# Three edits to a hybrid decoder layer on eight cores: values behind keys in the first retention steps, the last first-norm tiles two items earlier, and the samples' down product on halves of the array's columns

## The chip, the cores and the metric

The kernel runs on the 8 NeuronCores of one Trainium2 chip, two dies of four cores. Every core runs the same program on its own share of the data, without exchange between cores. The metric is the device time in microseconds of the slowest core, the median of several runs. In the profile PE is TensorE's matmul, PEld its weight load, DVE VectorE, ACT ScalarE, POOL GpSimd, SP SyncE (here only a queue of transfers).

## The reference

One layer: a first RMS norm, one projection to seven blocks (three for a gated convolution, then queries, keys, values and gates of an eight-head retention), an output projection with residual, a second norm, a gated feed-forward part with residual, and a final norm.

```python
xn = _rmsnorm(x, norm1_g)
b_gate, c_gate, h, q, k, v, g = jnp.split(xn @ w_in, cuts, axis=-1)
u = c_gate * h                                  # causal convolution of width 3 over u
conv_out = b_gate * conv
# retention in chunks of 128: rope(q), rope(k), decayed scores, state carried over chunks
ret_out = silu(g) * group_norm(o) * ret_norm_g
x = x + jnp.concatenate([conv_out, ret_out], axis=-1) @ w_out
xn = _rmsnorm(x, norm2_g)
x = x + (jax.nn.silu(xn @ w_gate) * (xn @ w_up)) @ w_down      # D_FF = 2816
y = _rmsnorm(x, final_norm_g)
```

There are 8 prompt sequences of 16 meta and 2048 own tokens, and 128 running sequences of 4 new tokens. A core holds one prompt sequence (tile 0 of 16 meta rows, tiles 1 to 16 of 128 rows) and 16 running sequences (tile 17, 64 rows, the "samples").

## The kernel before

All data stays on the chip between the stages. The order on each engine is written out by hand, one program function for each engine (`sync_prog`, `pool_prog`, `pe_prog`, `act_prog`, `dve_prog`); engines and transfers meet at semaphores, and a wait stops everything behind it on its engine.

Stage 1 is the first norm and the convolution. The norm of a tile goes ACT (square with a sum, line 979), POOL (reciprocal root, `rsqrt1`, line 496), ACT (scale, line 1007), PE (eight transposes, `norm1_tr`, line 693), DVE (columns to `XT`, `columns1`, line 1140). The convolution runs over 28 items of `CONV`; an item is three products (`conv_product`, line 701) of 8 matmuls each over 264, 256, 512 or, for the samples, 64 columns. The table `FRONT` says at which item the square and the scale of tiles 5 to 17 stand; their transposes and columns stand one item later (`BACK`). Items 16 to 19 are 512 columns wide. Items from 20 on read tile 16, and items with samples read tile 17. At item 16 POOL also issues the loads of the retention weights (`WRET`, line 555, four transfers) and of the samples' states (line 563); the last item (27) is preceded on PE by the meta tile's key and value products (line 710), which are the first readers of `WRET`.

Stage 2 is the retention, in 17 steps `i` over tiles in `ORDER` (the samples are step 9, `SIDX`). PE's step is: queries (`project(i, 0, 0)`, line 710), the values of the step before (`values(i - 1)`, lines 749 and 765), its state products (line 775), keys, value and gate projections (line 710), transposes of queries and keys (lines 791 and 797), an output projection of two steps before (line 819), scores (line 809). `Q_EARLY` puts the query product of steps 2 and 3 ahead of the scores of the step before. `values(i - 1)` waits for DVE's masked scores (line 1288), and these stand on DVE behind the group norm of the tile before (lines 1236, 1244, 1262, POOL's root at line 601, 1270). `head_sums` (line 1236) stands between the rotation of the queries and that of the keys (`rope`, lines 1148 and 1150); the sum on POOL of the rotated keys (line 517) is what the key transposes wait for.

Stage 3 is the feed-forward part: gate and up products (lines 916 and 920), then the down product (line 961) over 17 tiles in `DOWN`. A prompt tile is two banks of 22 matmuls over 512 columns. The samples come last: `dn_parts` splits their 1024 columns into 512, 256 and 256, three groups of 22 matmuls with a stationary operand of 64 columns, each group followed by DVE's residual add. Then the final norm of the samples: squares on ACT in two parts (lines 1113 and 1116), their sum on DVE (1387), the root on POOL (677), the scaled halves on DVE (1392) and ACT (1121), and two stores, by SP and by ACT.

Of the kernel before, what the change touches and what calls it, by code (L numbers as in the profile page):

```python
# [8 lines left out]
AF = mybir.ActivationFunctionType  # L9
# [22 lines left out]

CONV = [(cc, c0, c1, off) for cc in range(4) for (c0, c1, off) in ((0, 264, 2), (264, 528, 266))]
# [29 lines left out]
FRONT = {4: 5, 5: 6, 7: 7, 8: 8, 9: 9, 10: 10, 11: 11, 12: 12, 13: 13, 14: 14, 15: 15, 18: 16, 19: 17}  # L63
# [73 lines left out]
def tile_item(t):  # L137
# [21 lines left out]
    "o_x0", "o_x1", "o_x2", "o_x3", "o_y0", "o_y1", "o_y2", "o_y3", "o_yz", "o_nrs0", "o_nrs1", "o_nc", "o_nrp",  # L159
# [56 lines left out]
def build_nc():  # L216
# [17 lines left out]
    smP_d = din("smP", [128, 512])  # L234
    yp = dout("yp", [SEQ, D]); ys = dout("ys", [64, D]); nrpT = dout("nrpT", [128, 256])
# [134 lines left out]
    with contextlib.ExitStack() as st:  # L370
# [22 lines left out]
        def sync_prog(e):  # L393
# [65 lines left out]
            for j, t in enumerate(DOWN):  # L459
# [5 lines left out]
                else:  # L465
# [19 lines left out]
        def pool_prog(e):  # L485
# [195 lines left out]
        def pe_prog(e):  # L681
# [770 lines left out]
```

## Time and profile before

| | before |
|---|---|
| time, median of 3 runs | 837.82 us (837.15 to 838.07) |
| time of the profiled execution | 836.87 us |
| span of its slowest core (core 0) | 835.2 us |
| spans of all cores | 832.5 to 835.2 us |
| PE busy on core 0 | 801.5 us (96%) |
| DVE, ACT, POOL busy | 372.0, 241.6, 199.2 us |
| mean granted clock | 0.994 to 0.997 |

The profile is one execution, and its own time is 0.95 us under the median and 1.67 us over its longest span. PE is busy nearly all the time, so the time is PE's work, its waits, and what lies before its first and after its last matmul.

### The profile page before, as it was taken

Reading aid. Unit: us, or ns where it says so; the run is one execution under the profiler, and the core shown is the slowest. Engines: PE = TensorE matmul, PEld = TensorE weight load, DVE = VectorE, ACT = ScalarE, POOL = GpSimd, SP = SyncE. Lnnn points to the kernel's source line nnn. Section 1 sums busy time; section 2 is a strip of 40 time slices with the busy share of each in tenths; the row PEclk is TensorE's granted clock in tenths of the full one; section 3 lists DMA queues with packets and bytes.
Section 4 is the critical chain, followed back from the end, with each engine's and each line's share of the span. In section 5 each row is a group of like instructions: output and inputs, shape, how many; then the busy total and the mean of one; then the engine's idle time right before and its main releaser. Section 6 shows DMA issues by size and latency. Waiting matters only on the chain.

```text
span 835.2 us, 13998 instructions; the slowest of 8 cores (832.5 to 835.2 us)
## 1 busy us (share of the span) xinstructions
PE 801.5 (96%) x5003; PEld 434.9 (52%) x5054; DVE 372.0 (45%) x589; ACT 241.6 (29%) x456; POOL 199.2 (24%) x239
## 2 busy tenths in 40 slices
PE   3999897999999999899999999999999999999996
PEld 2885444455555555455555555555555544444444
DVE  4787566687787878532222222222222223222232
ACT  3585323445434454421111111211111111111111
POOL 5013014544678787401000010100000000000000
PEclk9999999999999999999999999999999999999999
DMA  8877937112122743126524344331211012333211
GB/s 176 190 232 147 196 55 126 51 77 98 68 78 89 159 159 114 69 56 160 99 54 83 69 74 79 66 62 31 46 26 26 1 50 101 126 110 117 101 64 64
DMA packets 24084, 78.27 MB, mean 94 GB/s; under 512 B 2752, under 2 KB 4544, under 8 KB 23248
## 3 DMA queue, kind: packets, MB, share of 16 engines
q0 software_dynamic: 8528, 27.92, 20.2%
q1 hardware_dynamic: 15264, 49.30, 17.6%
q8 instruction: 42, 0.69, 0.3%
q10 hardware_dynamic: 224, 0.15, 0.1%
q14 instruction: 26, 0.21, 0.1%
HBM read 85.68 MB, written 19.60 MB: 126 GB/s over the span
## 4 chain that ended last, share of the span: by engine, by line
PE 92%; DVE 3%; issue 2%; POOL 1%; DMA 1%; ACT 0%; SPq 0%; DVEq 0%; POOLq 0%; ACTq 0%
PE pb L961 19%; PE pb L916 19%; PE pb L920 19%; PE pb L710 12%; PE pb L701 11%; PE pb L819 6%; PE pb L693 1%; DMA sb_X<-xp 1%; PE pb L837 1%; POOL sb_gst L601 1%; PE pb L809 1%; DVE sb_xt L1140 1%; PE pb L749 0%; PE pb L775 0%; PE pb L828 0%
## 5 line engine op out<-in xcount | busy, mean ns | idle before, releaser
L916 PE MATMUL pb<-sb_xt,sb_gu 128*128 128x422 bf16 (+1 forms) x880 | 176.6, 343 | 2.5 <-DVE sb_wd L1334 2.5
L1342 DVE TENSOR_TENSOR sb_ht<-pb,sb_sgate 128x422 bf16<-128x422 f32 (+1 forms) x110 | 65.9, 599 | 249.9 <-PE pb L920 249.9
L920 PE MATMUL pb<-sb_xt,sb_gu 128*128 128x422 bf16 (+1 forms) x880 | 176.1, 343 | 0.0
L961 PE MATMUL pb<-sb_wd,sb_ht 128*128 128x512 bf16 (+2 forms) x755 | 160.8, 373 | 0.8
L1080 ACT ACTIVATE sb_sgate<-pb 128x422 f32<-128x422 f32 (+1 forms) x110 | 57.5, 523 | 247.9 <-PE pb L916 247.8
L710 PE MATMUL pb<-sb_ht,sb_xt 128*128 128x512 bf16 (+2 forms) x543 | 125.2, 381 | 1.3 <-issue 0.5
L916 PEld LDWEIGHTS pb<-sb_xt,sb_gu 128*128 128x128 bf16 x880 | 85.5, 97 | 74.7 <-issue 3.5
L920 PEld LDWEIGHTS pb<-sb_xt,sb_gu 128*128 128x128 bf16 x880 | 85.7, 97 | 72.8 <-issue 1.2
L961 PEld LDWEIGHTS pb<-sb_wd,sb_ht 128*128 128x128 bf16 (+1 forms) x770 | 76.0, 99 | 85.7 <-issue 0.4
L701 PE MATMUL pb<-sb_xt,sb_wd 128*128 128x264 bf16 (+3 forms) x666 | 90.8, 295 | 5.1 <-DVE sb_xt L1140 4.7
L710 PEld LDWEIGHTS pb<-sb_ht,sb_xt 128*128 128x128 bf16 (+2 forms) x560 | 53.7, 99 | 59.0 <-issue 1.3
L701 PEld LDWEIGHTS pb<-sb_xt,sb_wd 128*128 128x128 bf16 x672 | 59.1, 99 | 32.9 <-issue 5.9
L489 POOL DMA_DIRECT2D sb_gu<-gub x22 | 11.8, 539 | 240.8 <-PE pb L920 240.8
L819 PE MATMUL pb<-sb_ht 128*128 128x512 bf16 (+1 forms) x259 | 61.6, 380 | 0.8 <-issue 0.2
L1378 DVE TENSOR_TENSOR sb_X<-sb_X,pb 128x512 f32<-128x512 f32 (+2 forms) x35 | 23.5, 673 | 81.2 <-PE pb L961 81.2
L1105 ACT ACTIVATE sb_sgate<-sb_X 128x1025 bf16<-128x1025 f32 x16 | 17.0, 1062 | 136.8 <-DVE sb_X L1378 136.8
L677 POOL TENSOR_TENSOR sb_stat<-sb_stat,sb_neghalf 128x1 f32<-128x1 f32 (+1 forms) x17 | 9.2, 542 | 196.4 <-ACT sb_sgate L1105 188.3
L819 PEld LDWEIGHTS pb<-sb_ht 128*128 128x128 bf16 (+1 forms) x272 | 24.8, 98 | 26.2
L1392 DVE SCALAR_TENSOR_TENSOR sb_X<-sb_X,sb_stat,sb_xs 128x1024 f32<-128x1024 f32 (+1 forms) x17 | 21.3, 1254 | 35.4 <-POOL sb_stat L677 35.4
L1024 ACT ACTIVATE sb_xs<-sb_X,sb_stat 128x1024 bf16<-128x1024 f32 (+1 forms) x17 | 19.5, 1149 | 49.7 <-POOL sb_stat L595 49.7
L510 POOL TENSOR_TENSOR sb_wd<-sb_wd 128x512 bf16<-128x512 f32 x16 | 20.3, 1269 | 55.5 <-DVE sb_wd L1150 55.5
L1270 DVE TENSOR_TENSOR sb_wd<-sb_wd,sb_gst 128x512 bf16<-128x512 f32 (+1 forms) x17 | 15.9, 934 | 32.8 <-POOL sb_gst L601 32.8
(114 smaller groups left out, 717.1 us busy)
## 6 DMA issues: line engine op xcount, KB each, us to landing
sb_X<-xp SPq DMA_DIRECT2D x32, 512.0 KB, 4.6
yp<-sb_X SPq DMA_DIRECT2D x32, 512.0 KB, 2.6
sb_gu<-gub POOLq DMA_DIRECT2D x22, 512.0 KB, 6.8
sb_X<-yp SPq DMA_DIRECT2D x16, 512.0 KB, 3.3
sb_wd<-wdb POOLq DMA_DIRECT2D x11, 512.0 KB, 9.1
sb_ht<-wretb POOLq DMA_DIRECT2D x4, 1024.0 KB, 21.6
sb_wd<-cwb POOLq DMA_DIRECT2D x12, 256.0 KB, 9.8
sb_wd<-srT SPq DMA_DIRECT2D x8, 256.0 KB, 3.0
```

Source lines behind the costliest of these rows:

```text
L510: e.tensor_tensor(out=qrot[:n, :], in0=t1[:n, 0, :], in1=t2[:n, 0, :], op=ALU.add).then_inc(S["pool_q"], 1)
L701: ins = e.matmul(PB[bk][:, m0:m0 + c1 - c0], lhsT=CW[:, cc, br, kc, :], rhs=XT[:, kc, c0:c1], start=(kc == 0), stop=(kc == 7))
L710: ins = e.matmul(PB[bank][:n, :], lhsT=XT[:, kc, xcol(t):xcol(t) + n], rhs=WRET[:, kc, blk * 512:(blk + 1) * 512], start=(kc == 0), stop=( ...
L819: ins = e.matmul(PB[cb][:n, :], lhsT=MIXT[:, kc, mcol(t):mcol(t) + n], rhs=WOUT[:, kc, cb * 512:(cb + 1) * 512], start=(kc == 0), stop=(kc ...
L916: ins = e.matmul(PB[bg][:, :c1 - c0], lhsT=GU[:, f % 3, kc, 0:128], rhs=XT[:, kc, 16 + c0:16 + c1], start=(kc == 0), stop=(kc == 7))
L920: ins = e.matmul(PB[bu][:, :c1 - c0], lhsT=GU[:, f % 3, kc, 128:256], rhs=XT[:, kc, 16 + c0:16 + c1], start=(kc == 0), stop=(kc == 7))
L961: ins = e.matmul(PB[bk][:n, 0:o1 - o0], lhsT=HT[:, f, mcol(t):mcol(t) + n], rhs=WD[:, f, o0:o1], start=(f == 0), stop=(f == NFF - 1))
L1024: e.activation(out=xs[:n, j % 2, 0:D], in_=X[:n, (L_RES + j - 1) % 4, 0:D], func=AF.Copy, scale=stat[:n, t, 3:4]).then_inc(S["act_xs2"], 1)
L1080: e.activation(out=sgate[:, k % 2, :c1 - c0], in_=PB[gu_banks(k)[0]][:, :c1 - c0], func=AF.Silu).then_inc(S["act_silu"], 1)
L1342: e.tensor_tensor(out=HT[:, f, c0:c1], in0=PB[gu_banks(k)[1]][:, :c1 - c0], in1=sgate[:, k % 2, :c1 - c0], op=ALU.mult).then_inc(S["dve_ht ...
L1378: e.tensor_tensor(out=xr, in0=xr, in1=PB[bk][:n, 0:o1 - o0], op=ALU.add).then_inc(S["dve_xd%d" % q], 1)
L1392: e.scalar_tensor_tensor(out=X[:n, L % 4, 0:ncol], in0=X[:n, L % 4, 0:ncol], scalar=stat[:n, t, 5:6], in1=gf[:n, 0:ncol], op0=ALU.mult, op ...
```

## The change

1. `V_LATE = (2, 3, SIDX + 1)`: in steps 2 and 3 PE multiplies the keys before the values and the state products of the step before, and DVE rotates the keys before `head_sums`. Step `SIDX + 1` had this order already.
2. `FRONT` has tiles 16 and 17 at items 16 and 17 in place of 18 and 19, so their transposes and columns come at items 17 and 18.
3. The down product of the samples: for each of the 22 stationary tiles one matmul for columns 0 to 511 of the result, whose output is partitions 0 to 63 of a bank, and one for columns 512 to 1023, whose output is partitions 64 to 127 of the same bank. So 44 matmuls of 512 columns, alternating, in place of 22 of 512 and 44 of 256. The final norm of the samples then works on 128 partitions of 512 columns: DVE's add, ACT's square with a sum of each half row, a matmul with a matrix of ones (`pairs`) that adds the sums of the two halves, a DVE copy of that out of PSUM, POOL's root, one DVE scale, and two stores. `XZ`, `gz` and `pairs` are loaded by SP at tile 4 of the down product, and a sample tile is no longer loaded to `X`.

```diff
+V_LATE = (2, 3, SIDX + 1)
-FRONT = {4: 5, 5: 6, ..., 15: 15, 18: 16, 19: 17}
+FRONT = {4: 5, 5: 6, ..., 15: 15, 16: 16, 17: 17}
...
+            def values_and_state(i):
+                if i >= 1:
+                    values(i)
+                if i == 0:
+                    w.wait_ge("act_hsb", NCONV)
+                if i != SIDX:
+                    state_products(i)
...
-                if i >= 2 and i - 1 != SIDX:
-                    values(i - 1)
-                if i == 1:
-                    w.wait_ge("act_hsb", NCONV)
-                if i - 1 != SIDX:
-                    state_products(i - 1)
+                if i not in V_LATE:
+                    values_and_state(i - 1)
+                w.wait_ge("dve_rk", i)
+                w.wait_ge("dve_xa1", i - 3)
+                project(i, 1, 1, "pe_k")
+                if i in V_LATE:
+                    values_and_state(i - 1)
                 if i == 3:
                     w.wait_ge("act_sg", 2)
                     rows_tr(1)
-                w.wait_ge("dve_rk", i)
-                w.wait_ge("dve_xa1", i - 3)
-                project(i, 1, 1, "pe_k")
-                if i - 1 == SIDX:
-                    values(SIDX)
...
+            (bz, bs) = dn_banks(ZJ)
+            w.wait_ge("dve_xd0", ZJ - 3)
+            for f in range(NFF):
+                for cb in range(2):
+                    ins = e.matmul(PB[bz][64 * cb:64 * cb + 64, :], lhsT=HT[:, f, mcol(SAMPLE):mcol(SAMPLE) + 64],
+                                   rhs=WD[:, f, cb * 512:(cb + 1) * 512], start=(f == 0), stop=(f == NFF - 1),
+                                   skip_group_check=True)
+            ins.then_inc(S["pe_dz"], 1)
+            w.wait_ge("d_pairs", 16)
+            w.wait_ge("act_zsq", 1)
+            w.wait_ge("dve_xd1", ZJ - 3)
+            e.matmul(PB[bs][:, 0:1], lhsT=pairs[:, :], rhs=stat[:, SAMPLE, 6:7], start=True, stop=True).then_inc(
+                S["pe_zs"], 1)
...
+            w.wait_ge("dve_ze", 1)
+            w.wait_ge("dve_zx", 1)
             w.wait_ge("act_ysq", ZJ)
+            e.activation(out=junk[:, 0:513], in_=XZ[:, 0:513], func=AF.Square,
+                         accum_out=stat[:, SAMPLE, 6:7]).then_inc(S["act_zsq"], 1)
+            w.wait_ge("dve_zo", 1)
+            e.dma_start(out=ys[:, 512:D], in_=XZ[64:128, 0:512]).then_inc(S["o_z1"], 16)
...
+            w.wait_ge("pe_dz", 1)
+            w.wait_ge("d_xz", 32)
+            e.tensor_tensor(out=XZ[:, 0:512], in0=XZ[:, 0:512], in1=PB[bz][:, :], op=ALU.add).then_inc(S["dve_zx"], 1)
+            w.wait_ge("dve_zx", 1)
+            w.wait_ge("d_gz", 32)
+            e.scalar_tensor_tensor(out=zg[:, :], in0=XZ[:, 0:512], scalar=32.0, in1=gz[:, :], op0=ALU.mult,
+                                   op1=ALU.mult).then_inc(S["dve_zg"], 1)
+            w.wait_ge("pe_zs", 1)
+            e.tensor_copy(out=stat[:, SAMPLE, 4:5], in_=PB[bs][:, 0:1]).then_inc(S["dve_zs"], 1)
+            w.wait_ge("dve_zg", 1)
+            w.wait_ge("act_zsq", 1)
+            w.wait_ge("pool_rf", ZJ + 1)
+            e.tensor_scalar(out=XZ[:, 0:512], in0=zg[:, :], scalar1=stat[:, SAMPLE, 5:6], scalar2=None,
+                            op0=ALU.mult).then_inc(S["dve_zo"], 1)
```

PE, from the scores of step 1 to the projections of step 3. Before (809 scores, 749 and 765 values, 775 state, 710 projections, 791 and 797 transposes):

```order
L809 MATMUL pb<-sb_wd 128x128 x8
L749 MATMUL pb<-sb_wd 128x64 x8
L765 MATMUL pb<-sb_wd 128x128 x4
L775 MATMUL pb<-sb_wd 128x128 x4
L710 MATMUL pb<-sb_ht,sb_xt 128x512 x24
L791 MATMUL pb<-sb_ident,sb_wd 128x128 x4
```

The same place now (821 scores, 722 projections, 761 and 777 values, 787 state, 803 transposes):

```order
L821 MATMUL pb<-sb_wd 128x128 x8
L722 MATMUL pb<-sb_ht,sb_xt 128x512 x8
L761 MATMUL pb<-sb_wd 128x64 x8
L777 MATMUL pb<-sb_wd 128x128 x4
L787 MATMUL pb<-sb_wd 128x128 x4
L722 MATMUL pb<-sb_ht,sb_xt 128x512 x16
L803 MATMUL pb<-sb_ident,sb_wd 128x128 x4
```

Eight of the 24 projection matmuls, the keys, have moved ahead of the values, in step 2 as in step 3; from step 4 on the order is as before.

POOL around item 16 of stage 1, before (496 root, 575 a copy of two columns at an item's end, 553 to 563 the loads and fills of item 16):

```order
L496 TENSOR_TENSOR sb_stat<-sb_stat,sb_neghalf 128x1
L575 COPY sb_ht<-sb_ht 128x2
L553 DMA sb_sgate<-smP 128x512
L555 DMA sb_ht<-wretb 128x4096 x4
L558 COPY sb_ht<-sb_sgate 128x64x2
L561 MEMSET sb_wd 128x512
L562 MEMSET sb_wd 128x256
L563 DMA sb_gu<-srT 128x8x512
L575 COPY sb_ht<-sb_ht 128x2 x2
L496 TENSOR_TENSOR sb_stat<-sb_stat,sb_neghalf 128x1
```

And now (507 root, 586 copy, 564 to 574 the loads and fills):

```order
L586 COPY sb_ht<-sb_ht 128x2
L507 TENSOR_TENSOR sb_stat<-sb_stat,sb_neghalf 128x1
L564 DMA sb_sgate<-smP 128x512
L566 DMA sb_ht<-wretb 128x4096 x4
L569 COPY sb_ht<-sb_sgate 128x64x2
L572 MEMSET sb_wd 128x512
L573 MEMSET sb_wd 128x256
L574 DMA sb_gu<-srT 128x8x512
L586 COPY sb_ht<-sb_ht 128x2
L507 TENSOR_TENSOR sb_stat<-sb_stat,sb_neghalf 64x1
```

The root of tile 16 now stands ahead of the weights' loads on POOL, and the root of tile 17 one copy behind them.

## Rows read from the trace of the kernel before

**Rows 1.** The page: the chain that ended last, by engine.

```profile
PE 92%; DVE 3%; issue 2%; POOL 1%; DMA 1%; ACT 0%; SPq 0%; DVEq 0%; POOLq 0%; ACTq 0%
```

**Rows 2.** Timeline, 84 to 128 us: start, length, engine, line, [idle before <- releaser].

```profile
91.69 5.34 PE L701 MATMUL pb<-sb_xt,sb_wd 128*128 128x512 bf16 x24 [1.58 <-DVE sb_xt L1140]
...
98.32 13.32 PE L701 MATMUL pb<-sb_xt,sb_wd 128*128 128x64 bf16 x142 [0.95 <-DVE sb_xt L1140]
```

**Rows 3.** Timeline, 58 to 92 us, POOL at items 16 and 18.

```profile
71.46 0.58 POOL L553 DMA_DIRECT2D sb_sgate<-smP  x1 [0.33 <-issue]
...
82.90 0.56 POOL L496 TENSOR_TENSOR sb_stat<-sb_stat,sb_neghalf 128x1 f32<-128x1 f32 x1 [1.43 <-ACT sb_xs L979]
```

**Rows 4.** The line that issues `WRET`: lengths in ns, starts, landings.

```profile
L555 POOL DMA_DIRECT2D sb_ht<-wretb x4: 537/552/567, 72.0 to 73.6; - x4
DMA to landing us min/median/max: 12.3/21.6/33.0
```

**Rows 5.** Timeline, 84 to 128 us: the first readers of `WRET`.

```profile
111.57 3.62 PE L710 MATMUL pb<-sb_ht,sb_xt 128*16 128x512 bf16 x16
```

**Rows 6.** Timeline, 124 to 172 us: steps 2 and 3 of the retention.

```profile
129.92 0.41 PE L809 MATMUL pb<-sb_wd 64*128 64x128 bf16 x8
...
131.85 0.39 PE L749 MATMUL pb<-sb_wd 128*128 128x64 bf16 x8 [1.53 <-DVE sb_wd L1288]
...
132.31 0.39 PE L775 MATMUL pb<-sb_wd 128*128 128x128 bf16 x4
...
132.75 5.13 PE L710 MATMUL pb<-sb_ht,sb_xt 128*128 128x512 bf16 x23
132.82 0.68 DVE L1236 TENSOR_REDUCE sb_gst<-pb 128x8 f32<-128x512 f32 x1
...
134.59 0.69 DVE L1148 TENSOR_TENSOR sb_wd<-pb,sb_wd 128x512 f32<-128x512 f32 x1 [1.10 <-PE pb L710]
...
142.97 0.54 PE L749 MATMUL pb<-sb_wd 128*128 128x64 bf16 x8 [2.58 <-DVE sb_wd L1288]
...
145.01 5.85 PE L710 MATMUL pb<-sb_ht,sb_xt 128*128 128x512 bf16 x23 [0.22 <-issue]
...
150.70 0.39 PE L791 MATMUL pb<-sb_ident,sb_wd 128*128 128x128 bf16 x4
```

**Rows 7.** Windows: us, busy of PE, PEld, DVE, ACT, POOL, PEclk, DMA share, GB/s.

```profile
133.00:137.00 4.00, 4.00 (x20) 1.83 (x19) 2.89 (x6) 0.43 (x1) 2.12 (x2) 1.00 1.04 168
...
143.00:145.00 2.00, 1.79 (x20) 1.73 (x22) 1.60 (x3) 0.06 (x1) 0.88 (x1) 0.51 0.00 0
145.00:147.00 2.00, 1.99 (x6) 0.78 (x6) 0.00 (x0) 1.08 (x4) 0.38 (x1) 0.63 0.00 0
```

**Rows 8.** The chain of work that ended last, its last pieces.

```profile
807.23 10.74 PE pb L961 x49
818.02 10.49 PE pb L961 x69
```

**Rows 9.** Groups by line and shape, 660 to 836 us: count, busy us, mean ns.

```profile
L961 PEld LDWEIGHTS pb<-sb_wd,sb_ht 128*64 128x64 bf16 x66 | 7.1, 110 | 2.8 <-issue 0.4
...
L961 PE MATMUL pb<-sb_wd,sb_ht 128*64 128x512 bf16 x22 | 4.9, 380 | 0.0
...
L1368 DVE TENSOR_SCALAR sb_xs<-sb_xs 128x1024 f32<-128x1024 f32 x1 | 0.7, 684 | 0.0
```

**Rows 10.** Timeline, 800 to 836 us: the end.

```profile
822.13 1.29 DVE L1392 SCALAR_TENSOR_TENSOR sb_X<-sb_X,sb_stat,sb_xs 128x1024 f32<-128x1024 f32 x1 [2.15 <-POOL sb_stat L677]
...
829.12 0.42 ACT L1116 ACTIVATE sb_sgate<-sb_X 64x257 bf16<-64x257 f32 x1 [1.41 <-DVE sb_X L1378]
...
829.73 0.15 DVE L1387 TENSOR_TENSOR sb_stat<-sb_stat 64x1 f32<-64x1 f32 x1 [0.18 <-ACT sb_sgate L1116]
...
830.66 0.74 DVE L1392 SCALAR_TENSOR_TENSOR sb_X<-sb_X,sb_stat,sb_xs 64x512 f32<-64x512 f32 x1 [0.79 <-POOL sb_stat L677]
...
831.48 0.50 SPq L474 DMA_DIRECT2D ys<-sb_X  x1
```

More of the change, by code:

```diff
@@ L234, in build_nc @@
     smP_d = din("smP", [128, 512])
+    pairs_d = din("pairs", [128, 128])
     yp = dout("yp", [SEQ, D]); ys = dout("ys", [64, D]); nrpT = dout("nrpT", [128, 256])
@@ L318, in build_nc @@
     R4.back()
+    XZ = R4.f32(514)
+    gz = R4.f32(512)
     zg = R4.f32(512)
+    pairs = R4.f32(128)
     R4.back()
@@ L458, in sync_prog @@
             w.wait_ge("act_xs2", 17)
-            for j, t in enumerate(DOWN):
+            for j, t in enumerate(DOWN[:ZJ]):
                 L = L_FIN + j
@@ L464, in sync_prog @@
                         x1_stored(w, jj)
-                else:
+                if j == 4:
+                    x1_stored(w, SIDX)
+                    w.wait_ge("pe_up", NGU)
+                    for cb in range(2):
+                        e.dma_start(out=XZ[64 * cb:64 * cb + 64, 0:512], in_=ys[:, 512 * cb:512 * cb + 512]).then_inc(
+                            S["d_xz"], 16)
+                        e.dma_start(out=gz[64 * cb:64 * cb + 64, :],
+                                    in_=nf[512 * cb:512 * cb + 512].partition_broadcast(64)).then_inc(S["d_gz"], 16)
+                    e.dma_start(out=pairs[:, :], in_=pairs_d).then_inc(S["d_pairs"], 16)
+                if j >= 4:
                     w.wait_ge("dve_yo", j - 3)
@@ L470, in sync_prog @@
                 load_x(L, y_rows(t), rows(t))
-            for j in range(len(DOWN) - 4, len(DOWN)):
-                ncol = D if j < ZJ else 512
+            for j in range(ZJ - 4, ZJ):
                 w.wait_ge("dve_yo", j + 1)
-                e.dma_start(out=y_rows(DOWN[j])[:, 0:ncol], in_=X[:rows(DOWN[j]), (L_FIN + j) % 4, 0:ncol]).then_inc(
+                e.dma_start(out=y_rows(DOWN[j]), in_=X[:rows(DOWN[j]), (L_FIN + j) % 4, 0:D]).then_inc(
                     S["o_y%d" % ((L_FIN + j) % 4)], 16)
-            w.wait_ge("o_yz", 16)
-            for j in range(len(DOWN) - 4, len(DOWN)):
+            w.wait_ge("dve_zo", 1)
+            e.dma_start(out=ys[:, 0:512], in_=XZ[0:64, 0:512]).then_inc(S["o_z0"], 16)
+            for j in range(ZJ - 4, ZJ):
                 y_stored(w, j)
+            w.wait_ge("o_z0", 16)
+            w.wait_ge("o_z1", 16)
             w.wait_ge("o_nrs0", 16 * 4)
@@ L675, in pool_prog @@
                 else:
+                    n = 128
                     w.wait_ge("dve_zs", 1)
@@ L1303, in dve_prog @@
                 rope_q(i)
-                if i >= 2 and i - 1 != SIDX:
+                if i >= 2 and i not in V_LATE:
                     head_sums(i - 1)
                 rope_k(i)
-                if i - 1 == SIDX:
-                    head_sums(SIDX)
+                if i in V_LATE:
+                    head_sums(i - 1)
                 if i >= 2:
@@ L1424 @@
         "cwb": cwb, "wretb": wretb, "woutb": woutb, "gub": gub, "wdb": wdb,
-        "cs": cs, "tabs": tabs, "identf": identf, "smP": smP,
+        "cs": cs, "tabs": tabs, "identf": identf, "smP": smP, "pairs": c(np.tile(np.eye(64, dtype=np.float32), (2, 2))),
     }
```

76 lines of the change are left out of this document (26 added, 50 removed).

## The prediction, made before the changed kernel ran

> **What bounds the kernel now.** I read the chain of work that ended last first: PE is 92% of it, so whatever shortens PE's own work or its waits moves the end, and other engines count only where PE waits for them [rows 1]. Then I looked for PE's waits in the timeline at the three places that the change touches, and at the end for what stands behind the last matmul.
>
> In stage 1 the reader should see two waits of PE for the columns of a tile: 1.58 us for tile 16 and 0.95 us for tile 17, each before the products that read that tile [rows 2]. In stage 2 PE waits 1.53 us before the values in step 2 and 2.58 us before those in step 3, both for DVE's masked scores; in step 3 the next projections run slow, and the windows show why: the granted clock is 1.00 from 133 to 137 us, after the wait of 1.53, but 0.51 and 0.63 from 143 to 147 us, after the wait of 2.58 (a mix of 1.2 and 2.4 GHz) [rows 6, 7]. At the end PE's last matmul ends at 818.02 + 10.49 = 828.51 us and SP issues the samples' store at 831.48 us, 2.97 us later [rows 8, 10]. The rest, from there to the profiled time of 836.87 us, is a transfer and what lies outside the span.
>
> One size serves throughout. A product of 24 matmuls of 512 columns takes 5.34 us from its first start to its last end, and a single such matmul 0.380 us; so one starts every (5.34 - 0.38) / 23 = 0.216 us [rows 2, 9].
>
> **Tiles 16 and 17 two items earlier.** Nothing is added or removed; the same transposes and columns stand where no product yet needs them. Both waits go: 1.58 + 0.95 = 2.5 us. The cover for the columns is then two items of 24 x 0.216 = 5.2 us each, against a chain of a few us, so I keep no remainder.
>
> The price may lie on POOL. The root of tile 16 used to run at 82.90 us for 0.56 us, for item 18 [rows 3]. Two items earlier is 82.90 - 2 x 5.2 = 72.5 us, and it is now queued ahead of the loads of item 16, which began at 71.46 us [rows 3]. They then begin 0.33 us behind its end, at 73.4 us: 1.9 us late. The last of the four `WRET` transfers was issued at 73.6 us and landed 33.0 us later, at 106.6 us [rows 4]. PE first reads it at 111.57 us, in future at 111.57 - 2.5 = 109.1 us [rows 5]. A margin of 5.0 us becomes 5.0 - 2.5 - 1.9 = 0.6 us if all of the delay arrives at the end of the transfer. I take no cost. The bounds are 0 and 1.0 us, the latter if the transfers share their engines with two tile loads for stage 2, which also move earlier. The root of tile 17 now stands behind those loads on POOL; that delays ACT's scale of tile 17 by about 1 us at some 78 us, well before its transposes at about 85 us.
>
> **Keys before values, steps 2 and 3.** The keys wait for nothing late, so they fill the wait. Step by step from 130.32 us (131.85 - 1.53), where PE was done with the scores of step 1 [rows 6]:
>
> - Keys of step 2, 8 x 0.216 = 1.73: 132.05. The masked scores were ready at 131.85, so there is no wait; values and state products 0.90 (131.85 to 132.75): 132.95. Values and gate projections, 16 x 0.216 = 3.45: 136.4.
> - The sum of the rotated keys must be there for the transposes. DVE rotated the keys at 134.59 us because they came late; now they are ready at 132.05 and take the place of `head_sums` at 132.82 us [rows 6], 1.77 us sooner, against 1.3 us sooner for PE. No wait.
> - Transposes, queries of step 3 and scores take as long as before. All 24 projections ended near 132.53 + 24 x 0.216 = 137.7 (the first of them, whose record is missing, starting 0.22 before the 132.75 shown), and the wait began at 142.97 - 2.58 = 140.4, so 2.7 us: 139.1. Keys of step 3: 140.8.
> - Values of step 3 waited until 142.97. The chain behind that wait begins with the rotation of the keys, 1.77 us sooner, but `head_sums`, 0.68 us and 0.1 us until its result can be read, now comes between: about 1.0 us sooner, 142.0. So PE waits 1.2 us in place of 2.58.
> - After the shorter wait the clock should stay at 1.00, as it did after 1.53 us [rows 7]. Values, state and one group of transposes then take 1.0 us in place of 2.0 (142.97 to 145.01): 143.0. Two projections, 3.45: 146.4.
>
> The transposes of step 3 started at 150.70 us [rows 6]. The gain is 150.7 - 146.4 = 4.3 us, of which 2.9 are waits and the rest the clock: 2 x 0.49 + 2 x 0.37 = 1.7 us less what falls into the wait [rows 7]. What is late next is the masked scores of step 3, which gain about 0.3 us less than PE does; PE reached their values without a wait before, so at most 0.2 us is lost there. Step 10 keeps its order. Bounds of the part: 2.6 (the clock still falls) and 4.6.
>
> **The samples' down product.** Before, 22 x 1024 columns at 0.216 us for 512: 9.5 us. Now there are as many columns in 44 matmuls, in pairs that use the left and the right half of the array. No row of before shows two column halves at once. The nearest are the scores, which use 64 of the array's rows, four matmuls with the lower half and four with the upper: all eight take 0.41 us, where four matmuls of as many columns over all rows take 0.39 us [rows 6]. Eight one after the other would need four more starts of 0.054 us, about 0.60 us. So halves of the rows do run side by side. I take the same for halves of the columns: 22 x 0.216 = 4.75 us, a gain of 4.75. The other bound is one after the other, 44 x 0.216 = 9.5, no gain. Weight loads, 0.110 us each, are hidden under running matmuls in the rows of before [rows 9]; two in 0.216 us just fit.
>
> The Trainium skill ("TensorEngine Tiling (Array Packing)", Key Properties) says that tiles of the array work independently and may load and multiply in parallel, and "TensorE: Matmul & The Clock Gate", Measured speedup vs the span model, gives 2.38 times for three column tiles. Scaled to two (1.59) that is an estimate of 6.0 us for this product, and a total of 828.3 in place of 827.1. No run here shows it yet.
>
> Behind the last matmul, from its end to SP's issue:
>
> - release 0.1, add of 128 x 512 from PSUM 0.69 (a DVE pass of that shape out of PSUM [rows 6]), 0.15 to its reader: 0.94;
> - ACT's square with its sum: 0.61 us for 257 columns from start to the reader's start [rows 10], for 513 about 0.2 more: 0.83;
> - the matmul with `pairs`, one column of 32-bit data. It is not in the rows. At least 0.2 us; at most 0.8, two lone matmuls of 0.38 [rows 9]. I take 0.45, as it is a tiny one, and 0.1 of release: 0.55;
> - DVE's small pass to the start of the scale, root included: 829.73 to 830.66 = 0.93 [rows 10];
> - the scale: half of 0.684 for 1024 columns [rows 9], 0.34, and 0.1 to the issue: 0.44.
>
> Together 3.69 us against 2.97: 0.7 us lost, bounds 0.4 and 1.5 (a scale as slow as today's 0.74 [rows 10]). DVE must be free when the product ends: PE's end is now 828.51 - 4.75 = 823.76 us in the old time, and DVE's scale of the last prompt tile ends at 822.13 + 1.29 = 823.42 [rows 10]. It just is. SP's five new issues, 0.5 us each [rows 10], stand ahead of one store and one load that have most of four tiles of 44 x 0.216 = 9.5 us to land: nothing.
>
> **The sum.** 2.5 + 4.3 + 4.75 - 0.7 = 10.85, rounded down for the 0.1 or so at step 3: 10.75 us. The profiled execution's 836.87 becomes 826.1; it was 0.95 us under the median, so the median of 837.82 becomes 827.1. That is 1.3%. The likeliest case's own range is 825.7 to 828.5.
>
> **The rivals.**
>
> The column halves run one after the other. For it: only row halves are shown to overlap, and both column halves must be fed from all 128 partitions with different data at once. Against it: the row halves. The gain of 4.75 goes, the longer tail stays: 831.9. Chance 0.19.
>
> The clock still falls in step 3. For it: a wait of 1.2 us remains, amid small matmuls. Against it: no fall after 1.53 us. 1.7 us more: 828.8. Chance 0.10.
>
> The retention weights come late. The margin of 0.6 us is thin, and the slowest of eight cores decides. Up to 1.0 us more: 828.1. Here the first edit would still do what it says, but give part of it back at 109 us. Chance 0.06.
>
> On the other side: the two halves hinder each other, and a weight load must wait for the other half's running matmul. Then each of the 44 shows its full 0.380 and its load of 0.110 [rows 9]: 21.6 us in place of 9.5. With the tail and the other gains, 12.1 + 0.7 - 6.7 = 6.1 us slower: 843.9. It turns slower once a matmul costs more than (9.5 + 6.0) / 44 = 0.35 us. Against it: before, loads hide under matmuls on the same rows. Chance 0.04. The Trainium skill ("TensorE: Matmul & The Clock Gate", Part 3, The mechanism) states that a weight load overlaps running matmuls only when its row group differs; by that rule the loads here would all be exposed. The trace of before does not agree: with a load before each matmul one still starts every 0.216 us [rows 2].
>
> **How the numbers follow.** Likeliest 0.60, serial halves 0.19, clock 0.10, weights late 0.06, slower 0.04, and 0.01 for something that cancels the gains. Leaving out the last three sorts of outcome beyond it, the range runs from 825.5 to 832.2, so that the serial case is inside. A measurement of this kernel tells about 0.2% (1.7 us) from no change. Faster by more 0.94, within 0.01, slower 0.05.
>
> **What would show it.** PE without the two waits of about 1.6 and 1.0 us before items 20 and 21, and `WRET` landing before its first reader. No wait before the values in step 2, one of 1.2 us in step 3, PEclk at 1.00 there, transposes of step 3 some 6.8 us sooner than 150.7. The samples' matmuls starting in pairs at 0.216 us, 4.9 us in all, and 3.7 us from the last of them to the store's issue. The prediction is wrong if those 44 take 9.5 us, which is where I am least sure.

## The result, and the profile after

The changed kernel takes 827.15 us, the median of 4 runs (827.01 to 827.7), beside 837.49 us for the kernel before (4 runs, 836.96 to 838.07): a ratio of 0.9878 with a 95% interval of 0.9861 to 0.9895, so 10.3 us faster. The prediction was 827.1 us. The profiled execution took 827.01 us; its slowest core is core 5 with a span of 825.3 us, and the spans of all cores lie between 823.2 and 825.3 us. The rows of before are of core 0 and these are of core 5, so it is lengths that are compared below and not places in time. All medians here and below leave out executions in which the cores of one die ran at a lower granted clock.

The chain of work by engine, after. PE's share has fallen from 92% [rows 1], DMA's has come up to 3%:

```profile
PE 89%; DMA 3%; DVE 3%; issue 2%; POOL 2%; ACT 1%; SPq 0%; DVEq 0%; POOLq 0%; ACTq 0%
```

**Stage 1.** Timeline of PE, 68 to 112 us, after (L713 is what was L701, L722 what was L710). Columns as in [rows 2]:

```profile
79.81 5.34 PE L713 MATMUL pb<-sb_xt,sb_wd 128*128 128x512 bf16 x24
...
85.42 23.69 PE L713 MATMUL pb<-sb_xt,sb_wd 128*128 128x512 bf16 x192
...
109.26 2.97 PE L722 MATMUL pb<-sb_ht,sb_xt 128*16 128x512 bf16 x13
```

The rows after 85.42 us have no bracket: both waits of [rows 2] are gone, and the products run on until the first reader of `WRET`. POOL and the loads, after:

```profile
72.81 0.54 POOL L507 TENSOR_TENSOR sb_stat<-sb_stat,sb_neghalf 128x1 f32<-128x1 f32 x1 [1.46 <-ACT sb_xs L1009]
73.31 0.58 POOL L564 DMA_DIRECT2D sb_sgate<-smP  x1
73.88 2.12 POOL L566 DMA_DIRECT2D sb_ht<-wretb  x4
```

```profile
L566 POOL DMA_DIRECT2D sb_ht<-wretb x4: 537/552/567, 73.9 to 75.4; - x4
DMA to landing us min/median/max: 11.8/22.8/32.4
```

The last `WRET` load is issued at 75.4 us in place of 73.6 and lands 32.4 us later, at 107.8; PE first reads it at 109.26 us, with no wait. The margin was 5.0 us and is 1.5; on the eight cores it is 1.5 to 4.4 us, and on none does PE wait there for a load.

**Steps 2 and 3.** Timeline of PE, 126 to 160 us, after (821 scores, 761 values, 803 transposes):

```profile
127.60 0.41 PE L821 MATMUL pb<-sb_wd 64*128 64x128 bf16 x8
127.94 1.90 PE L722 MATMUL pb<-sb_ht,sb_xt 128*128 128x512 bf16 x8
129.68 0.40 PE L761 MATMUL pb<-sb_wd 128*128 128x64 bf16 x8
...
139.68 0.39 PE L761 MATMUL pb<-sb_wd 128*128 128x64 bf16 x8 [1.35 <-DVE sb_wd L1309]
...
144.03 0.39 PE L803 MATMUL pb<-sb_ident,sb_wd 128*128 128x128 bf16 x4
...
146.30 0.41 PE L821 MATMUL pb<-sb_wd 64*128 64x128 bf16 x8
...
148.38 0.39 PE L840 MATMUL pb<-sb_ident,sb_wd 128*128 128x128 bf16 x4
148.96 1.89 PE L722 MATMUL pb<-sb_ht,sb_xt 128*128 128x512 bf16 x8 [0.20 <-DVE sb_X L1302]
150.68 0.40 PE L761 MATMUL pb<-sb_wd 128*128 128x64 bf16 x8
```

The wait of step 2 is gone and that of step 3 is 1.35 us in place of 2.58 (1.35 or 1.36 on all eight cores). Windows, after (columns as in [rows 7]): the clock stays at 1.00 behind the wait, where [rows 7] had 0.51 and 0.63.

```profile
138.00:142.00 4.00, 2.65 (x29) 1.62 (x28) 4.00 (x8) 1.68 (x6) 1.17 (x1) 1.00 0.02 4
142.00:146.00 4.00, 4.00 (x27) 2.01 (x24) 3.14 (x6) 1.83 (x4) 3.19 (x4) 1.00 0.00 0
```

**The end.** Timeline, 806 to 830 us, after:

```profile
812.46 4.94 PE L985 MATMUL pb<-sb_wd,sb_ht 128*64 128x512 bf16 x44
...
817.58 0.69 DVE L1412 TENSOR_TENSOR sb_gu<-sb_gu,pb 128x512 f32<-128x512 f32 x1 [0.82 <-PE pb L985]
818.41 0.64 ACT L1141 ACTIVATE sb_sgate<-sb_gu 128x513 bf16<-128x513 f32 x1 [3.79 <-DVE sb_gu L1412]
...
819.39 0.35 PE L992 MATMUL pb<-sb_stat,sb_gu 128*128 128x1 f32 x2 [1.99 <-ACT sb_sgate L1141]
819.85 0.16 DVE L1418 COPY sb_stat<-pb 128x1 f32<-128x1 f32 x1 [0.71 <-PE pb L992]
...
820.80 0.48 DVE L1422 TENSOR_SCALAR sb_gu<-sb_gu,sb_stat 128x512 f32<-128x512 f32 x1 [0.79 <-POOL sb_stat L689]
821.36 0.50 SPq L485 DMA_DIRECT2D ys<-sb_gu  x1
```

All 44 matmuls take 4.94 us; in the trace they start in pairs, 3 or 4 ns apart within a pair and, after the first, 212 or 213 ns from one pair to the next. From their end at 817.40 to SP's issue at 821.36 it is 3.96 us, where it was 2.97. `x2` at L992 is one matmul of the program, with 32-bit operands; the trace has two loads and two matmuls for it. The matrix `pairs` is not full of ones: it has them only where its row and its column are equal or 64 apart, so that each partition gets the sum of the two halves of its own row and of no other.

Groups by line and shape, 810 to 823 us, after (count, busy us, mean ns): the weight loads of the 44 matmuls.

```profile
L985 PEld LDWEIGHTS pb<-sb_wd,sb_ht 128*64 128x64 bf16 x44 | 2.4, 110 | 2.5 <-issue 0.4
```

A load takes 0.110 us, so 44 of them are 4.84 us, but some load is running during 2.4 us only: the loads too run side by side in pairs.

A wait that the change does not touch stands at the start of the feed-forward part. Timeline and windows, after:

```profile
334.36 2.97 PE L932 MATMUL pb<-sb_xt,sb_gu 128*128 128x422 bf16 x8 [2.52 <-DVE sb_wd L1355]
```

```profile
335.00:337.00 2.00, 2.00 (x7) 0.91 (x6) 0.00 (x0) 0.00 (x0) 0.00 (x0) 0.50 0.00 0
```

Here the clock does fall: 0.50 from 335 to 337 us, 1.2 GHz in place of 2.4. On seven of the eight cores it is then 4.42 to 4.54 us from the start of the gate product to the values behind the up product; core 0 has the same wait of 2.52 us, keeps its clock at 1.00, and needs 2.85.

### The profile page after: what moved, and what is told of

Same layout as the page of the kernel before. It is cut to its first block, busy times and chain, and to the rows that moved or that the text cites. A ratio compares the mean times of both kernels' runs of the same rounds, so it can differ in the third digit from the quotient of the medians.

```text
span 825.3 us, 14008 instructions; the slowest of 8 cores (823.2 to 825.3 us)
## 1 busy us (share of the span) xinstructions
PE 799.1 (97%) x5034; PEld 429.7 (52%) x5034; DVE 370.8 (45%) x587; ACT 240.7 (29%) x453; POOL 199.2 (24%) x239
## 4 chain that ended last, share of the span: by engine, by line
PE 89%; DMA 3%; DVE 3%; issue 2%; POOL 2%; ACT 1%; SPq 0%; DVEq 0%; POOLq 0%; ACTq 0%
PE pb L932 19%; PE pb L936 19%; PE pb L977 18%; PE pb L722 12%; PE pb L713 8%; PE pb L831 6%; DMA sb_X<-xp 2%; DMA sb_wd<-cwb 1%; PE pb L849 1%; PE pb L705 1%; POOL sb_gst L612 1%; PE pb L985 1%; PE pb L821 1%; DVE sb_X L1302 0%; PE pb L761 0%
## 5 line engine op out<-in xcount | busy, mean ns | idle before, releaser
L977 PE MATMUL pb<-sb_wd,sb_ht 128*128 128x512 bf16 x704 | 152.1, 379 | 0.0
L722 PE MATMUL pb<-sb_ht,sb_xt 128*128 128x512 bf16 (+2 forms) x560 | 127.0, 379 | 0.3 <-DVE sb_X L1302 0.2
L977 PEld LDWEIGHTS pb<-sb_wd,sb_ht 128*128 128x128 bf16 x704 | 68.9, 98 | 83.0
L713 PE MATMUL pb<-sb_xt,sb_wd 128*128 128x512 bf16 (+3 forms) x672 | 91.6, 296 | 2.1 <-DVE sb_xt L1161 2.1
L722 PEld LDWEIGHTS pb<-sb_ht,sb_xt 128*128 128x128 bf16 (+2 forms) x560 | 53.2, 98 | 58.5 <-issue 0.8
L713 PEld LDWEIGHTS pb<-sb_xt,sb_wd 128*128 128x128 bf16 x672 | 59.2, 99 | 30.2 <-issue 3.0
L831 PE MATMUL pb<-sb_ht 128*128 128x512 bf16 (+1 forms) x272 | 64.1, 380 | 0.0
L1402 DVE TENSOR_TENSOR sb_X<-sb_X,pb 128x512 f32<-128x512 f32 x32 | 22.0, 688 | 77.3 <-PE pb L977 77.3
L689 POOL TENSOR_TENSOR sb_stat<-sb_stat,sb_neghalf 128x1 f32<-128x1 f32 x17 | 9.2, 542 | 192.8 <-ACT sb_sgate L1135 188.0
L1407 DVE SCALAR_TENSOR_TENSOR sb_X<-sb_X,sb_stat,sb_xs 128x1024 f32<-128x1024 f32 x16 | 20.6, 1285 | 34.6 <-POOL sb_stat L689 34.6
```

What stands on the lines that cost most here:

```text
L713: ins = e.matmul(PB[bk][:, m0:m0 + c1 - c0], lhsT=CW[:, cc, br, kc, :], rhs=XT[:, kc, c0:c1], start=(kc == 0), stop=(kc == 7))
L722: ins = e.matmul(PB[bank][:n, :], lhsT=XT[:, kc, xcol(t):xcol(t) + n], rhs=WRET[:, kc, blk * 512:(blk + 1) * 512], start=(kc == 0), stop=( ...
L831: ins = e.matmul(PB[cb][:n, :], lhsT=MIXT[:, kc, mcol(t):mcol(t) + n], rhs=WOUT[:, kc, cb * 512:(cb + 1) * 512], start=(kc == 0), stop=(kc ...
L977: ins = e.matmul(PB[bk][:n, :], lhsT=HT[:, f, mcol(t):mcol(t) + n], rhs=WD[:, f, cb * 512:(cb + 1) * 512], start=(f == 0), stop=(f == NFF ...
L1402: e.tensor_tensor(out=xr, in0=xr, in1=PB[dn_banks(j)[cb]][:n, :], op=ALU.add).then_inc(S["dve_xd%d" % cb], 1)
L1407: e.scalar_tensor_tensor(out=X[:n, L % 4, 0:D], in0=X[:n, L % 4, 0:D], scalar=stat[:n, t, 5:6], in1=gf[:n, :], op0=ALU.mult, op1=ALU.mult) ...
```

## The experiments

The kernels ran in four sets, each beside the kernel before on one chip; its medians there were 837.48, 837.11, 837.4 and 837.53 us. The ratios are to these. An interval is about 0.15% of the time to either side, so two kernels less than some 1.2 us apart are told apart by their traces and not by their times. The last column subtracts medians of different sets. Rows are of the slowest core of each kernel where no core is named.

| kernel | median us | ratio, 95% interval | over the changed kernel |
|---|---|---|---|
| changed kernel | 827.15 | 0.9878 (0.9861 to 0.9895) | |
| values first again | 831.43 | 0.993 (0.9916 to 0.9944) | +4.3 |
| tiles 16, 17 late again | 830.06 | 0.9914 (0.9901 to 0.9927) | +2.9 |
| halves alone | 833.28 | 0.9951 (0.9937 to 0.9965) | +6.1 |
| both on one half | 831.97 | 0.9938 (0.9925 to 0.9951) | +4.8 |
| halves, 22 then 22 | 831.18 | 0.9932 (0.9919 to 0.9945) | +4.0 |
| halves, groups of 11 | 829.72 | 0.9907 (0.989 to 0.9923) | +2.6 |
| halves, groups of 4 | 827.94 | 0.9883 (0.9865 to 0.9902) | +0.8 |
| DVE's order alone undone | 827.55 | 0.9886 (0.9872 to 0.99) | +0.4 |
| keys first in step 2 alone | 830.27 | 0.9917 (0.9904 to 0.993) | +3.1 |
| keys first in step 3 alone | 828.55 | 0.9898 (0.9882 to 0.9914) | +1.4 |
| keys, then value projection, in step 3 | 826.64 | 0.9874 (0.9856 to 0.9892) | -0.5 |
| last state add ahead of the residual | 824.16 | 0.9841 (0.9826 to 0.9856) | -3.0 |

**Each edit by itself.** Three kernels take back the order in steps 2 and 3, the front table, and both.

```diff
-V_LATE = (2, 3, SIDX + 1)
+V_LATE = (SIDX + 1,)
```


> The changed kernel with keys behind values again in steps 2 and 3 (the first edit undone alone). Theory: that edit is worth two shorter waits and the half clock of step 3, less 0.3 us that step 4 gives back, 4.0 us in all; so 831.1 us where the changed kernel takes 827.1, with a wait of about 2.6 us before the values of step 3 and a granted clock near 0.5 for some 3 us behind it. Rival: the clock would be back to full either way and the edit is worth the waits alone, 2.3 us: 829.4.

```diff
-FRONT = {..., 15: 15, 16: 16, 17: 17}
+FRONT = {..., 15: 15, 18: 16, 19: 17}
```


> The changed kernel with tiles 16 and 17 of the first norm back at items 18 and 19. Theory: both waits of PE return, 2.5 us: 829.6, and the weights' transfers are issued 1.9 us earlier again, which buys nothing as their first reader did not wait. Rival: the later issue of the weights costs something that the trace of one core hides, so undoing gives part of it back: 828.6 to 829.1.

Both of these edits together:

> Only the down product of the samples on the two halves of the array's columns; both orders as in the kernel before. Theory: the product takes 4.9 us in place of 9.7, the tail behind it 1.0 us more: 3.8 us faster than before, 833.7 at 837.5. Rival: the halves do not overlap and it is 1.0 us slower than before, the changed kernel owing all its gain to the orders.

Measured: +4.3, +2.9 and +6.1 us, the last 4.2 us faster than before. Together the edits make 4.3 + 2.9 + 4.2 = 11.4 against 10.3; the 1.1 us too much are within the intervals of three differences. The trace of the first has the two waits back, 1.53 and 2.69 us (2.58 before), and it says something on the clock. Windows of cores 6 and 7, values first again:

```profile
core 6: us, PE busy (x) PEld busy (x) DVE busy (x) ACT busy (x) POOL busy (x), PEclk, DMA share, GB/s
139.00:146.00 7.00, 6.11 (x45) 3.29 (x46) 5.66 (x11) 1.77 (x5) 3.07 (x3) 1.00 0.00 1
...
core 7: us, PE busy (x) PEld busy (x) DVE busy (x) ACT busy (x) POOL busy (x), PEclk, DMA share, GB/s
139.00:146.00 7.00, 5.23 (x33) 3.03 (x34) 4.27 (x8) 1.32 (x5) 1.27 (x1) 0.76 0.00 0
```

Timeline of core 6, the same kernel:

```profile
139.89 0.39 PE L761 MATMUL pb<-sb_wd 128*128 128x64 bf16 x8 [2.69 <-DVE sb_wd L1309]
```

Core 7 has the same wait of 2.69 us, at 140.77, and loses its clock; core 6 does not. From these values to the transposes of step 3 it is 6.08 us on core 6 and 7.61 on core 7. The other six fall like core 7, with 7.47 to 7.76 us (their waits are 2.68 or 2.69 us, on core 3 2.59). In the kernel before it is 6.08 us on core 5 and 7.73 to 7.77 on the seven others, all behind a wait of 2.58 or 2.59 us; with the halves alone, behind the same wait, cores 0 and 2 have 6.08. A wait of this length loses the clock on most cores, not on all, and where it does it costs up to 1.7 us; the slowest core sets the time.

In the trace with the old front table the waits of [rows 2] are back at their old lengths, 1.58 and 0.95 us.

**Do the column halves run side by side?** One kernel gives all 44 matmuls to the left half (the second 22 into another bank), one runs all left ones before all right ones.

```diff
-ins = e.matmul(PB[bz][64 * cb:64 * cb + 64, :], lhsT=...
+ins = e.matmul(PB[(bz, bs)[cb]][0:64, :], lhsT=...
```


> The changed kernel with the 44 matmuls of the samples' down product all on the left half of the columns, the second 22 into another bank; columns 512 to 1023 of the samples' output are then not computed. Same count, same shapes, same weight loads, same alternation. Theory: only matmuls on different halves run at once, so the product takes 44 x 0.216 = 9.5 us and the time is 4.7 us longer, 831.8. Rival: the gain comes from something else in the form (fewer groups, no split at 256 columns), and the time stays at 827.1.

```diff
-            for f in range(NFF):
-                for cb in range(2):
+            for cb in range(2):
+                for f in range(NFF):
```


> The changed kernel with the same 44 matmuls in another order: first all 22 for the left half of the array's columns, then all 22 for the right half. Theory: matmuls start in program order and only neighbours can run side by side, so this is one after the other, 9.5 us in place of 4.9: 4.6 us longer, 831.8. Rival: each half has its own stream, as the scores suggest, whose eight matmuls are written four and four and still take the time of four; then 827.1. In between if the engine looks ahead over a limited number.

The product in the two timelines, one half and 22 then 22:

```profile
812.47 9.68 PE L986 MATMUL pb<-sb_wd,sb_ht 128*64 128x512 bf16 x44
```

```profile
812.50 8.85 PE L985 MATMUL pb<-sb_wd,sb_ht 128*64 128x512 bf16 x44
```

On one half the 44 take 9.68 us, one after the other at 0.216, and cost 4.8 us of time. Alternating halves save 9.68 - 4.94 = 4.74 us, all of it: the gain is the other half of the array and not the shape of the matmuls. With 22 then 22 only 0.83 us of it remain. The starts show where: 216 ns apart except at the seam, where they read 6, 210, 30, 186, 30, 186, 30 ns. That is four pairs, 4 x 0.216 = 0.86 us. So neither 9.5 us nor 4.9 came out, and the expectation's third case, in between, holds. A record does not name its half, but two starts on one half never stand 6 or 30 ns apart. The last four left matmuls ran beside the first four right ones, so the first right one started some three places ahead of its turn. The Trainium skill ("TensorE: Matmul & The Clock Gate", Part 3, The mechanism) states that matmuls start and end strictly in program order. The trace does not agree with that for starts on different halves.

Groups of four and of eleven test that reach.

```diff
+for (f, cb) in [(f, cb) for g in range(0, NFF, 4) for cb in range(2)
+                for f in range(g, min(g + 4, NFF))]:
```


> The changed kernel with the 44 matmuls in groups of four for the left half and four for the right. In the blocked order four pairs at the seam of the two blocks started together and no others: the first matmul of the right half started with the fourth last of the left. Theory: a matmul of the other half can start up to four places early, so groups of four overlap as fully as the alternating order: 4.9 us, 827.1. Rival: only direct neighbours overlap outside such a seam, some 5 pairs of 22, and the product takes 8.6 us: 830.8.

The same with 11 in place of 4:

> The changed kernel with the 44 matmuls of the samples' down product in groups of eleven: eleven on the left half of the columns, eleven on the right, and so on. Theory: TensorE starts matmuls in program order, but looks about four matmuls ahead, so a right-half matmul can run beside a left-half one only when it stands at most four places behind it. Then four pairs overlap at each of the three seams (as the one seam of the blocked order saved 9.68 - 8.85 = 0.83 us): 9.68 - 3 x 0.83 = 7.2 us for the product in place of 4.94, and a total 2.3 us over the changed kernel's 827.15, some 829.4. Rival: what cost the blocked order its overlap was only that one half had nothing left to run beside at the start and the end; then groups of eleven lose at most one group's length at either end, 4.94 + 11 x 0.216 = 7.3 us if each half only waits its turn once, but the starts in the middle would come in pairs 0.216 apart over whole groups and not over four at a seam. So the starts tell the two apart, not the time; a third outcome, a product of about 5 us (827.2), would show a look-ahead of eleven or more.

Groups of four, then groups of eleven:

```profile
813.18 4.96 PE L985 MATMUL pb<-sb_wd,sb_ht 128*64 128x512 bf16 x44
```

```profile
813.61 7.18 PE L985 MATMUL pb<-sb_wd,sb_ht 128*64 128x512 bf16 x44
```

In groups of four the product loses nothing: 4.96 us against 4.94. (The 0.8 us between the medians is below what the times can tell.) Groups of eleven have three seams, each with the same starts as above (5 or 6, 210, 30, 186, 30, 186, 30 ns), four pairs at each: 9.68 - 3 x 0.83 = 7.19 us expected, 7.18 measured. So in this kernel, with 64 columns, all 128 rows and 512 columns of data each, a matmul runs beside one on the other half when it stands at most four places behind it in the program; other shapes were not run.

**What steps 2 and 3 each give, and whether DVE's side matters.** Two kernels keep keys first in one step only; one keeps PE's new order in both and gives DVE its old one, `head_sums` ahead of the rotation of the keys.

```diff
-V_LATE = (2, 3, SIDX + 1)
+V_LATE = (2, SIDX + 1)
```


> The changed kernel with keys before values in step 2 only. Theory: the wait of 1.5 us in step 2 goes, but TensorE gains more there than the chain of the masked scores of step 3, so the wait in step 3 grows from 2.6 to about 3 us and the granted clock falls behind it; of the edit's 4.0 us about 1 is left: 830.1. Rival: the two waits are independent and 1.5 us are kept: 829.6 or less.

With `V_LATE = (3, SIDX + 1)`:

> The changed kernel with keys before values in step 3 only. Theory: the keys, 1.7 us, fill most of the wait of 2.6 in step 3, and with 0.9 us left the clock does not fall: 1.7 + 1.7 = 3.4 us of the gain less what step 4 gives back, while step 2 keeps its wait: 827.9 to 828.3. Rival: the clock falls after either wait as the two together are as long as before, and only 1.7 us are kept: 829.4.

DVE alone:

> The changed kernel with only VectorE's side of the first edit undone: the sums over heads stand ahead of the rotation of the keys again in steps 2 and 3, while TensorE keeps keys before values. Theory: the masked scores behind both gain and lose nothing, the rotated keys come 0.6 us later and TensorE's transposes wait 0.1 to 0.2 us: 827.1 to 827.4. Rival: VectorE's exchange is the part that shortens the chain to the masked scores, and the time is about 1 us longer, 828.1.

The wait before the values of step 3, keys first in step 2 alone, then in step 3 alone:

```profile
139.79 0.39 PE L761 MATMUL pb<-sb_wd 128*128 128x64 bf16 x8 [3.19 <-DVE sb_wd L1309]
```

```profile
139.72 0.39 PE L761 MATMUL pb<-sb_wd 128*128 128x64 bf16 x8 [0.77 <-DVE sb_wd L1309]
```

Step 2 alone removes its wait of 1.53 us, but PE then reaches step 3 sooner, and the wait there grows from 2.69 to 3.19; the clock falls on all eight cores (0.59 to 0.84 from 139 to 146 us). It gives 4.3 - 3.1 = 1.2 us. Step 3 alone cuts that wait to 0.77 us, keeps the clock at 1.00 on all eight, and gives 4.3 - 1.4 = 2.9 us. Both orders add up.

DVE's side gives nothing in the medians, and in the traces it costs. With its old order and PE's new one the wait before the values of step 3 is shorter, 1.12 to 1.14 us on every core (timeline of PE):

```profile
140.40 0.39 PE L761 MATMUL pb<-sb_wd 128*128 128x64 bf16 x8 [1.12 <-DVE sb_wd L1309]
```

From the scores of step 1 to the transposes of step 4 it is 28.54 to 28.56 us on the eight cores, in place of 28.94 to 28.96. The expectation that the masked scores lose nothing by `head_sums` standing behind the keys was wrong by some 0.2 us. So of the first edit PE's order is what gains, and DVE's exchange gives 0.4 us of it back in this stretch.

**The two waits that are left.** In step 3 the value projection as well can stand ahead of the values:

```diff
                 w.wait_ge("dve_xt2", i - 4)
                 project(i, 2, 2, "pe_v")
+                if i == 3:
+                    values_and_state(i - 1)
```


> The changed kernel with more ahead of the waiting values in step 3: keys, the transposes of the normed rows, the projection of the values, and only then values and state products of the step before. Theory: this fills the remaining wait of 1.35 us before the values, but VectorE's chain is what PE then meets in step 4, where it already waits 0.2 and 0.3 us; so at most 0.3 us faster, 826.9. Rival: the wait of 1.35 us was the last one and all of it is gained: 825.8.

Timeline of PE from 134 us on, keys and value projection first:

```profile
139.71 0.40 PE L761 MATMUL pb<-sb_wd 128*128 128x64 bf16 x8
...
142.87 0.38 PE L809 MATMUL pb<-sb_ident,sb_wd 128*128 128x128 bf16 x4 [0.38 <-POOL sb_wd L528]
...
147.75 0.38 PE L840 MATMUL pb<-sb_ident,sb_wd 128*128 128x128 bf16 x4 [0.59 <-DVE sb_wd L1293]
148.35 1.89 PE L722 MATMUL pb<-sb_ht,sb_xt 128*128 128x512 bf16 x8 [0.21 <-DVE sb_X L1304]
```

The wait of 1.35 us before the values is gone and comes back in pieces, before the key transposes, the transposes of the output rows and the next queries. From the scores of step 2 to the transposes of step 4 it is 20.46 us in both kernels (135.47 to 155.93; 136.08 to 156.54), and from the scores of step 1 on 28.94 to 28.96 us on every core of both. The 0.5 us between the medians is below what the times can tell. Each of the waits is for DVE or POOL: in these steps they set the pace, and this other order of PE only moves the wait.

Before the gate product DVE adds the last sample state (L1355), behind two residual adds and the columns. It reads bank 4, which the first gate product writes, so that product waits for it.

```diff
+                if i == NORD - 1:
+                    sample_state(i - SIDX - 1)
                 if i >= 3:
                     residual(i - 2, 1)
                 if i >= 4:
                     columns2(i - 3)
```


> The changed kernel with VectorE's last add to the samples' states (the one that the first gate product waits for, 2.5 us at 334 us) moved from behind the residual and the columns of the last step to ahead of them. Theory: PE waits 1.9 us less, and as after other short waits the granted clock does not fall, which is worth up to 1.7 us more: 3.3 us faster than the changed kernel, 823.8. Rival: the residual and the columns that are now later make PE wait at the next transposes, and 1 us or less is left, 826.1 or more.

Timeline and a window, last state add ahead of the residual:

```profile
333.35 1.59 PE L932 MATMUL pb<-sb_xt,sb_gu 128*128 128x422 bf16 x8 [0.80 <-DVE sb_wd L1325]
```

```profile
335.00:337.00 2.00, 2.00 (x24) 1.42 (x24) 0.46 (x1) 1.67 (x2) 0.55 (x1) 1.00 0.48 184
```

The wait is 0.80 us in place of 2.52, and the clock is 1.00 on all eight cores from 326 to 341 us. From PE's second-norm transposes (L849) to the values that follow the gate and up products (L761) it is 4.92 us in place of 8.32: 1.7 of the 3.4 are the wait, the rest is the clock. The 3.0 us between the medians agree. At 824.16 us this is the fastest of the kernels that ran.

## Why the prediction was right, and where its steps were off

The total was right, and so was where each edit gains. Two terms were off, both by under half a microsecond, one loss came at another place, and DVE's half of the first edit was not weighed by itself.

- **Tiles 16 and 17:** 2.5 us predicted. From the transposes ahead of item 16 to the first reader of `WRET` it is 41.15 us (68.11 to 109.26) in place of 43.68 (67.89 to 111.57): 2.53. Undone alone, 2.9. Counted from the same transposes the loads were issued 1.6 us later, where 1.9 was predicted: the first load stands right behind the root, without the 0.33 us of [rows 3]. The margin came out at 5.0 - 2.5 - 1.6 + 0.6 = 1.5 us, not 0.6, as the last load also landed 0.6 us faster after its issue than in [rows 4]. So "weights late" did not happen; its condition was never met.
- **Keys first:** 4.3 us predicted to the transposes of step 3. From the scores of step 1 it is 16.43 us there (127.60 to 144.03) against 20.78 [rows 6]: 4.35. The wait is 1.35 us (predicted 1.2) and the clock stays at 1.00 on every core. Undone alone, 4.3. The values of step 3 started 12.08 us after the scores of step 1 in place of 13.05, so the masked scores were ready 0.97 us sooner, against 1.0 predicted. The argument from one core was thinner than it looked: in the trace of before core 5 kept its clock behind the same wait, and the experiments show the same for other cores. That most cores fall, the slowest among them, is what made the term real. "Clock still falls" is refuted at 1.35 us; it holds at 2.5 to 3.2 us on most cores. The prediction counted `head_sums` into the chain behind the rotation of the keys and did not ask what DVE's old order would give: by the experiment on DVE alone 0.2 us less wait before the values of step 3, and 0.4 us less in all up to the transposes of step 4.
- **What is late next:** at most 0.2 us was given for masked scores of step 3. These are not late (no bracket at 150.68). PE waits instead for DVE's residual add, before the queries that follow in step 4 (the bracket of 0.20 us at 148.96): they start 2.66 us after the scores of step 3 (146.30 to 148.96), where it was 2.30 (152.97 to 155.27), so 0.36 lost. The place was wrong, and the term too small. The timeline of the kernel before has no bracket there:

```profile
152.97 0.41 PE L809 MATMUL pb<-sb_wd 64*128 64x128 bf16 x8
...
155.27 1.89 PE L710 MATMUL pb<-sb_ht,sb_xt 128*128 128x512 bf16 x8
```

- **Halves of the columns:** 22 x 0.216 = 4.75 us of gain predicted; 9.68 - 4.94 = 4.74 between one half and two, and 9.74 - 4.94 = 4.80 against the 66 matmuls of before (818.77 to 828.51). "One after the other" is refuted by the 4.94 us, and "the halves hinder each other" by starts 3 or 4 ns apart. The estimate of 6.0 us from the Trainium skill ("TensorE: Matmul & The Clock Gate", Measured speedup vs the span model) was too long. The Trainium skill's rule that a weight load overlaps only when its row group differs ("TensorE: Matmul & The Clock Gate", Part 3, The mechanism) does not hold here: every load uses all rows, and 44 loads of 0.110 us, 4.84 us in all, are hidden in a product of 4.94 us whose matmuls start every 0.216 us in pairs. The trace agrees with the Trainium skill ("TensorEngine Tiling (Array Packing)", Key Properties) that tiles load and multiply in parallel.
- **The tail:** 3.69 us predicted, 3.96 measured, so 1.0 us lost in place of 0.7. By its terms: release and add 1.01 (0.94 predicted), square to the matmul's start 0.98 (0.83), the `pairs` matmul to DVE's start 0.46 (0.55), copy and root 0.95 (0.93), scale to the issue 0.56 (0.44). The term mis-sized most is the square (0.15 us): ACT's pass of 513 columns took 0.64 us, and 0.34 more pass until the matmul on its sum starts. The scale is 0.48 us for 512 columns, not half of the 1024-column pass of [rows 9].

The sum as measured: 2.53 + (4.35 - 0.36) + 4.80 - 0.99 = 10.33 us, against 10.34 between the medians, nearer than the medians can tell. The predicted sum was 10.75, so 0.4 us too large: 0.29 of it in the tail and 0.26 behind step 3, less 0.13 by which the three gains were too small. That the total still came within 0.1 us is luck in part: it was taken from a median of 837.82, and the kernel before has 837.49 over four runs; these 0.33 us nearly cancel the 0.4.

## What to carry to other kernels

When a stationary operand has 64 columns, put its two outputs on partitions 0 to 63 and 64 to 127 of a bank and alternate them in the program, or keep them at most four matmuls apart: the product here took half the time (4.94 us in place of 9.68). A wait of PE in the middle of dense work costs its length and, after 2.5 to 3.2 us here, the lower clock behind it on most cores; so work that fills part of a wait can be worth more than its length (step 3 alone: 1.9 us less wait, 2.9 us less time). Putting what PE waits for earlier on its own engine does the same with less change: 3.0 us for one moved add. When two orders leave the same engine as the pace-maker, moving PE's work only moves the wait. And when an edit reorders two engines, undo each alone: here one of the two gave a little back.

## What the runs showed of the hardware

- TensorE overlaps these matmuls (128 rows, 64 columns, 512 columns of data) on different column halves across a distance of four in the program, not more: 4.94 us alternating, 4.96 in groups of four, 7.18 in groups of eleven, 8.85 at 22 then 22, 9.68 on one half.
- Weight loads of the two halves run side by side as well: 44 loads of 0.110 us keep the load path busy for 2.4 us.
- A wait of 2.58 to 2.69 us before the values of step 3 lost the clock on seven, seven and six of eight cores (kernel before, values first again, halves alone) and left it at 1.00 on the others. The wait of 2.52 us before the gate product lost it on six of eight cores in the kernel before, on seven in the changed kernel, and on four with tiles 16 and 17 late again. With 1.35 us no core lost it, with 3.19 all did. Which of the two happens in between cannot be told from the length of the wait alone, and what decides it stays open.
- One matmul of 32-bit operands over 128 x 128 and one column shows as two loads and two matmuls. From the start of the first to the start of the DVE copy that reads it is 0.46 us.
